# Layer 0's modulation sums moved out of the expert loop into the projection, the merge and the key stage

### What is the reference?

```python
def modulation(cond, w_mod_l, b_mod_l):
    m = jax.nn.silu(cond) @ w_mod_l + b_mod_l          # (1024) @ (1024, 6144), f32
    return jnp.split(m[:, None, :], 6, axis=-1)

def trunk_layer(...):                                  # run for l = 0, 1
    sh1, sc1, g1, sh2, sc2, g2 = modulation(cond, w_mod_l, b_mod_l)
    h = rms_norm(x, norm1_l) * (1 + sc1) + sh1
    qa, ka, va, qb, kb, vb, gb, qc, kc, vc, mg = split_proj(h @ w_in_l)
    ...                                                # three mixers: oa, ob, oc
    x = x + g1 * merge_out(mg, merge_heads(oa), ob, merge_heads(oc), wbr_l, wout_l)
    h2 = rms_norm(x, norm2_l) * (1 + sc2) + sh2
    x = x + g2 * peer(h2, pwq_l, psk_l, pu_l, pv_l)    # 16384 experts, 8 heads, top 16
```

### What does the change do?

`LATE_STEPS`, the modulation steps beside the projection of layer 0, grow from three parts to four (27 to 36 steps). Four parts of layer 1 (36 steps) are summed beside the units of layer 0's merge, two steps a turn, in a ring of four rows. The last two parts (18 steps) are taken at the end of the key stage of layer 0 by TensorE alone: a matmul of the condition, copied to all columns, with each block of `w_mod`. The expert loop keeps none of this work. The 16 bias transfers of layer 0 move from SyncE in the first norm to GpSimd at the start of the projection.

```diff
-LATE_STEPS = modulation_steps([(0, part) for part in (2, 3, 4)])
-EXPERT_STEPS = modulation_steps([(1, part) for part in range(6)] + [(0, 5)])
+LATE_STEPS = modulation_steps([(0, part) for part in (2, 3, 4, 5)])
+MERGE_STEPS = modulation_steps([(1, part) for part in (0, 1, 3, 4)])
+MERGE_RING = 4
+KEY_STEPS = modulation_steps([(1, 2), (1, 5)])
+KEY_RING = RAW * UNIT // D
 # norm, SyncE
-                if first:
-                    expand_biases(sp, b, a, l)
 # norm, TensorE (second norm of layer 0), and a copy of pm into b.cols[1][:, 2:4] on VectorE
+                if mix:
+                    for i, place in enumerate(merge_places(b)[2:]):
+                        last = sum_columns(pe, b, pm[:, i * KD:i * KD + KD], place)
 # project, GpSimd
+                if l == 0:
+                    expand_biases(pool, b, a, l)
 # merge
-        pieces = [0, 1] if l == 0 else []
+        pieces = [(gate, c) for gate in range(2) for c in range(2)] if l == 0 else []
+        first_step = 2
+        steps = MERGE_STEPS if l == 0 else []
+        turns = len(merge_units()) + OUT_AHEAD - first_step
+        beside_units = {first_step + i: range(len(steps) * i // turns, len(steps) * (i + 1) // turns)
+                        for i in range(turns)}
 # merge, SyncE
+                    for step in beside_units.get(n - RAW + 2, ()):
+                        load_modulation(sp, a, rows, steps, step, next_in, next_used)
 # merge, VectorE
+                    for step in beside_units.get(n, ()):
+                        if step == 0:
+                            dve.wait_ge(reordered, 1)
+                        add_modulation(dve, b, rows, merge_places(b), steps, step, next_in, next_used)
 # merge, TensorE, at unit 12
+                        pe.wait_ge(next_used, 2 * MOD_STEPS)
+                        for i, place in enumerate(merge_places(b)[:2]):
+                            last = sum_columns(pe, b, pc[:, (2 + i) * KD:(3 + i) * KD], place)
 # key_scores, SyncE
+                for n in range(len(KEY_STEPS)):
+                    if n < KEY_RING:
+                        wait_split(sp, PH - RAW + n * D // UNIT)
+                    load_modulation(sp, a, rows, KEY_STEPS, n, gate_in, gate_used)
 # key_scores, ScalarE, before choice.keep
+                for i in range(2):
+                    act.wait_ge(gate_used, MOD_STEPS * (i + 1))
+                    act.activation(b.gate[1][:, i, :], sums[i][:, :, :].rearrange("p c n -> p (c n)"), ACT.Copy)
 # key_scores, TensorE, after the last score
+                for n, (i, _, _, k) in enumerate(KEY_STEPS):
+                    pe.wait_ge(gate_in[n % KEY_RING], 16 * (n // KEY_RING + 1))
+                    for c in range(2):
+                        if k < KD:
+                            last = pe.matmul(sums[i][:, c, :], condition[:, k, :], rows[:, n % KEY_RING, cs], ...)
+                        else:
+                            last = pe.matmul(sums[i][:, c, :], b.ones[0:1, :], rows[0:1, n % KEY_RING, cs], ...)
+                    last.then_inc(gate_used, 1)
+                pe.wait_ge(gate_kept, 2)
                 choice.turn(pe, b)
 # experts
-                    if s + 3 in turn_of:
-                        load_modulation(sp, a, raw, steps, turn_of.index(s + 3), landed, used)
-                    if s in turn_of:
-                        add_modulation(dve, b, raw, sums, steps, turn_of.index(s), landed, used)
-                        sum_everywhere(pe, b, pg[:, n % 2, :], sums[:, i, c * 512:c * 512 + 512]).then_inc(piece, 1)
```

More of the change, by code:

```diff
@@ L288, in add_modulation @@
     rows = slice(0, P) if k < KD else slice(0, 1)
-    src, dst = raw[rows, n % ring, :], sums[rows, i, :]
+    src, dst = raw[rows, n % ring, :], sums[i][rows, :]
     dve.wait_ge(landed[n % ring], 16 * (n // ring + 1))
@@ L312, in sum_everywhere, with late_places, merge_places @@
     return pe.matmul(out, b.ones[:, :], sums, start=True, stop=True, skip_group_check=True)
-LATE_STEPS = modulation_steps([(0, part) for part in (2, 3, 4)])
-EXPERT_STEPS = modulation_steps([(1, part) for part in range(6)] + [(0, 5)])
+LATE_STEPS = modulation_steps([(0, part) for part in (2, 3, 4, 5)])
[3 more added lines that the diff above has]
+KEY_RING = RAW * UNIT // D
+def late_places(b):
+    return [b.late_sums[:, 0, :], b.late_sums[:, 1, :], b.late_sums[:, 2, :], b.gate[0][:, 1, :]]
+def merge_places(b):
+    return [b.late_sums[:, 1, :], b.late_sums[:, 2, :], b.gate[1][:, 0, :], b.gate[1][:, 1, :]]
 FIRST_STEPS = modulation_steps([(0, 0), (0, 1)])
@@ L397, in norm @@
         own = ps[:, 2 * (NQ - 1):2 * NQ, :].rearrange("p c n -> p (c n)")
+        if first or mix:
+            pm = ctx.enter_context(psum(nc, "ps_cols", [P, 512], F32))
         if first:
-            sums = b.late_sums[:, 0:2, :]
-            pm = ctx.enter_context(psum(nc, "ps_cols", [P, 512], F32))
+            sums = [b.late_sums[:, i, :] for i in range(2)]
         with stage(nc, "squared", "dve_done", "rooted", "scaled", "turned", "h_done", "hi_done", "lo_done",
@@ L495, in _ @@
                     low(j)
+                if mix:
+                    dve.wait_ge(summed, 1)
+                    link(dve.tensor_copy(b.cols[1][:, 2:4, :], pm[:, 0:2 * KD].rearrange("p (i k) -> p i k", i=2)))
             @block.tensor
@@ L524, in _ @@
                         pe.wait_ge(used, MOD_STEPS * (i + 1))
-                        last = sum_columns(pe, b, pm[:, i * KD:i * KD + KD], sums[:, i, :])
+                        last = sum_columns(pe, b, pm[:, i * KD:i * KD + KD], sums[i])
+                    last.then_inc(summed, 1)
+                if mix:
+                    for i, place in enumerate(merge_places(b)[2:]):
+                        last = sum_columns(pe, b, pm[:, i * KD:i * KD + KD], place)
                     last.then_inc(summed, 1)
@@ L623, in _ @@
                     for step in late[n - 2] if 2 <= n < 2 + len(late) else ():
-                        add_modulation(dve, b, rows, b.late_sums, LATE_STEPS, step, late_landed, late_used)
+                        add_modulation(dve, b, rows, late_places(b), LATE_STEPS, step, late_landed, late_used)
                     if n >= 3 and n % 2:
@@ L1330, in merge @@
             pg = ctx.enter_context(psum(nc, "ps_gate", [P, 512], F32))
-        pieces = [0, 1] if l == 0 else []
+        pieces = [(gate, c) for gate in range(2) for c in range(2)] if l == 0 else []
[4 more added lines that the diff above has]
+                        for i in range(turns)}
+        if l == 0:
+            rows = ctx.enter_context(sbuf(nc, "next_rows", [P, MERGE_RING, D]))
         second = b.mg[:, :, :].rearrange("p t n -> p (t n)")
@@ L1344, in merge @@
         with stage(nc, "high", "split", "multiplied", "gated", "joined", "merged", "turned", "hi_done", "lo_done",
-                   "columns", "columns_kept", "piece", "piece_kept", "reordered", also=landed) as (
+                   "columns", "columns_kept", "piece", "piece_kept", "reordered", "next_used",
+                   *[f"next_in{j}" for j in range(MERGE_RING)], also=landed) as (
                 high, split, multiplied, gated, joined, merged, turned, hi_done, lo_done, columns, columns_kept, piece,
-                piece_kept, reordered), nc.Block() as block:
+                piece_kept, reordered, next_used, *next_in), nc.Block() as block:
             @block.sync
@@ L1380, in _ @@
                     if 1 <= n <= len(pieces):
-                        c = pieces[n - 1]
+                        gate_n, c = pieces[n - 1]
                         act.wait_ge(piece, n)
-                        act.activation(b.gate[l][:, 0, c * 512:c * 512 + 512], pg[:, :], ACT.Copy).then_inc(piece_kept, 1)
+                        act.activation(b.gate[l][:, gate_n, c * 512:c * 512 + 512], pg[:, :], ACT.Copy)\
+                            .then_inc(piece_kept, 1)
                     if n % R3 == 0 and n >= R3:
@@ L1414, in _ @@
                         join(n // R3 - 1)
+                    if n == 14 and l == 0:
+                        dve.wait_ge(columns, 2)
+                        dve.tensor_copy(b.cols[1][:, 0:2, :], pc[:, 2 * KD:4 * KD].rearrange("p (i k) -> p i k", i=2))\
+                            .then_inc(columns_kept, 1)
+                    for step in beside_units.get(n, ()):
+                        if step == 0:
+                            dve.wait_ge(reordered, 1)
+                        add_modulation(dve, b, rows, merge_places(b), steps, step, next_in, next_used)
                 for g in first_half:
@@ L1431, in _ @@
                             last = sum_columns(pe, b, pc[:, i * KD:i * KD + KD], second[:, i, :])
+                        last.then_inc(columns, 1)
+                    if n == 12 and l == 0:
+                        pe.wait_ge(next_used, 2 * MOD_STEPS)
+                        for i, place in enumerate(merge_places(b)[:2]):
+                            last = sum_columns(pe, b, pc[:, (2 + i) * KD:(3 + i) * KD], place)
```

(50 more changed lines are left out.)

### What does the profiler show before the change?

The page is one execution under the profiler, slowest core; times in us unless marked ns, Lnnn a source line. Parts: engine busy times, 40 slices in busy tenths (PEclk is TensorE's granted clock), DMA queues, the critical chain, the costliest instruction groups (busy, mean ns, idle before and its releaser), DMA issues. The chain is left out here.

```text
span 2104.5 us, 24624 instructions; the slowest of 8 cores (2057.7 to 2104.5 us)
## 1 busy us (share of the span) xinstructions
PE 1670.1 (79%) x8748; PEld 1352.7 (64%) x8748; DVE 1403.3 (67%) x2374; ACT 826.9 (39%) x1252; POOL 263.8 (13%) x234
## 2 busy tenths in 40 slices
PE   2689779968257598899988989989979768655987
PEld 2577557858256597787877878878858656442332
DVE  5486754547987575778777778778755557695343
ACT  2223644433079653344444444444443355421001
POOL 0060110015000000000000000000004020034553
PEclk9989869988678899999999999999989978886999
DMA  8694334544005999999999999999446328515997
GB/s 263 189 270 151 87 113 164 175 77 87 1 1 160 205 245 235 235 240 240 237 231 228 236 237 241 228 228 216 112 136 203 128 92 271 185 67 168 313 314 257
DMA packets 267289, 392.67 MB, mean 187 GB/s; under 512 B 27073, under 2 KB 176865, under 8 KB 267041
## 3 DMA queue, kind: packets, MB, share of 16 engines
q1 hardware_dynamic: 219409, 320.32, 60.2%
q0 software_dynamic: 15120, 55.06, 7.8%
q10 hardware_dynamic: 32640, 15.74, 4.0%
HBM read 371.43 MB, written 21.71 MB: 187 GB/s over the span
## 5 line engine op out<-in xcount | busy, mean ns | idle before, releaser
L230 PE MATMUL ps_act<-h_hi,u_hi 128*128 128x256 f32 x1024 | 304.0, 297 | 84.9 <-DVE u_lo L2305 84.7
L231 PE MATMUL ps_act<-h_lo,u_hi 128*128 128x256 f32 x1024 | 293.4, 287 | 0.0
L232 PE MATMUL ps_act<-h_hi,u_lo 128*128 128x256 f32 x1024 | 293.2, 286 | 0.0
L244 ACT ACTIVATE w_high<-w_raw 128x2048 fp32r<-128x2048 f32 x93 | 177.9, 1915 | 279.0 <-PE proj_acc L232 130.5
L254 DVE TENSOR_TENSOR w_low<-w_raw,w_high 128x2048 fp32r<-128x2048 f32 x86 | 204.3, 2386 | 106.4 <-ACT w_high L244 69.3
L230 PEld LDWEIGHTS ps_act<-h_hi,u_hi 128*128 128x128 f32 x1024 | 199.7, 195 | 112.7 <-DVE u_lo L2305 107.2
L2270 ACT ACTIVATE w_hi<-gates_tile 128x256 fp32r<-128x256 f32 x128 | 53.4, 417 | 415.4 <-DVE gates_tile L2315 373.5
L231 PEld LDWEIGHTS ps_act<-h_lo,u_hi 128*128 128x128 f32 x1024 | 199.9, 195 | 5.5 <-issue 3.1
L254 POOL TENSOR_TENSOR w_low<-w_raw,w_high 128x2048 fp32r<-128x2048 f32 x7 | 33.7, 4815 | 1337.1 <-ACT w_high L244 1337.1
L230 PE MATMUL expert_acc<-v_hi,w_hi 128*128 128x512 f32 x512 | 200.9, 392 | 0.1
L231 PE MATMUL expert_acc<-v_lo,w_hi 128*128 128x512 f32 x512 | 200.7, 392 | 0.0
(11 more groups left out here) (348 smaller groups left out, 3418.0 us busy)
## 6 DMA issues: line engine op xcount, KB each, us to landing
w_raw<-w_in_in SPq DMA_DIRECT2D x64, 1024.0 KB, 9.5
gates_tile<-peer_u_in SPq DMA_DIRECT2D x512, 128.0 KB, 11.3
gates_tile<-peer_v_in SPq DMA_DIRECT2D x128, 512.0 KB, 16.1
gates_tile_later<-w_mod_in SPq DMA_DIRECT2D x56, 512.0 KB
gates_tile<-gate_scratch ACTq DMA_DIRECT2D x120, 128.0 KB, 10.7
late_rows<-w_mod_in SPq DMA_DIRECT2D x24, 512.0 KB
w_raw<-w_branch_in SPq DMA_DIRECT2D x12, 1024.0 KB, 7.6
proj<-w_mod_in SPq DMA_DIRECT2D x16, 512.0 KB, 8.1
```

What stands on the lines that cost most here:

```text
L230: pe.matmul(out, ah, bh, start=first, stop=False, skip_group_check=True)
L231: pe.matmul(out, ah, bl, start=False, stop=False, skip_group_check=True)
L232: return pe.matmul(out, al, bh, start=False, stop=last, skip_group_check=True)
L244: act.activation(b.whi[:, n % b.spl, :], b.wraw[:, raw, :], ACT.Copy).then_inc(high, 1)
```

### What were the times without the change?

| what | value |
|---|---|
| time, median of 3 runs (lowest to highest) | 2105.78 us (2098.2 to 2108.93) |
| the profiled execution: span of the slowest core, core 5 | 2104.5 us |
| spans of the other cores | 2057.7 to 2089.4 us |
| TensorE, VectorE, ScalarE, GpSimd busy | 79%, 67%, 39%, 13% |
| `w_mod` loads: in the expert loop, projection, first norm | 56, 24, 16, of 512 KB each |
| issue to landing of a `w_mod` load in the expert loop, median | 22.2 us |
| multiply-add step on VectorE in the expert loop | 49 x 1284 ns |
| matmul against ones, 128x512 f32, in the expert loop (two for a piece) | 28 x 590 ns |
| last query keys on VectorE to the expert weights (`slots_t`) kept | 550 to 592 us |

### What did the forecast say?

The prediction took DMA to hold layer 0's expert loop from turn 14 on. The loop's gain of 88 us, less 11 for the projection, 13 for the merge and 4 for the key stage, gave 2046 us, between 2018 and 2076 us.

### Did it help?

Run time went down by 2.3%.

The kernel takes 2050.93 us after the change (median of 4 runs, 2042.59 to 2060.1) against 2106.61 us before: ratio 0.9765, 95% interval 0.9732 to 0.9798. The profiled execution after spans 2040.8 us on its slowest core, core 7; before it was 2104.5 us on core 5.

The account below looks back on a forecast made before the run.

Parts of the forecast that it names:

- the loop was held by DMA: Layer 0's expert loop: from turn 14 on DMA holds it, engines at 1.08 with 241 GB/s; VectorE waits for `w_mod` blocks.
- a turn would then take 5.6 to 5.7 us: Expert loop after the change: 5.5 us a turn by TensorE, but 1.18 MB of loads a turn keeps it slightly slower.
- The gain of 88 us: Layer 0's expert loop, 808 us for 128 turns before, gets 88 us shorter at 5.6 to 5.7 us a turn.
- the projection would pay 11 us: Layer 0's projection, nearly full on DMA with VectorE 87% busy: 4.2 MB more cost up to 16 us, 11 taken.
- they change nothing of note: Layer 0's bias transfers, moved from SyncE to GpSimd: claimed to have no notable effect; no time was given to them.
- the merge would pay 13 us: Layer 0's merge: 36 VectorE steps of 1.28 us, about 300 GB/s of traffic, delayed splits and added column sums cost 13 us.
- the key stage would pay 4 us: Layer 0's key stage: 36 matmuls, 42 us, hide mostly behind VectorE's choice of experts; 4 us stick out.

### Why was the prediction nearly right, and which term missed?

The main cause of the measured outcome is the traffic taken out of layer 0's expert loop. That loop took 787 us on the median core before (809 us on the slowest) and 711 us on all cores after. With the modulation loads alone, nothing consuming them, it took 766 us, 55 us more than without any; with the VectorE steps and the sums by TensorE but only four loads it took 735 us, 24 us more. The two add up to 79 us against 76 us measured for both. So the bytes of `w_mod`, and not the work on them, held the loop for most of that time.

- That the loop was held by DMA, and not by VectorE's steps: right. With only four of the loop's modulation loads but all its steps the kernel took 2048.24 us, ratio 0.9746, within the interval of the kernel after. Over the loop the DMA share fell from 1.01 to 0.90 with the change, and a 128 KB `peer_u` block lands 6.1 us after its issue instead of 11.6 us. The steps in the middle of the loop left TensorE idle for 3 us of 500 at most. The other 24 us are, on the median core, some 7 us in which TensorE stood because VectorE waited for the very first block (11.2 us on core 7, where VectorE waited 16.2 us), some 2 us of slow matmuls behind that stop, and some 12 us of matmuls against ones, an estimate from their spacing of 0.43 us; the idle time in the middle of the loop is the rest.
- That a turn would then take 5.6 to 5.7 us, since the remaining loads need 214 GB/s, close to what the full queues gave: too careful. It took 5.55 us, TensorE busy for 710.85 of 711 us. The full engines had carried 235 to 244 GB/s of the mixed traffic (by core, 850 to 1350 us), and the 212 GB/s left put them at 0.90. The gain of 88 us was forecast from the loop of core 5, 809 us, the longest of the eight. Against that loop the gain was 98 us, 10 more than forecast; on the median core, whose loop had taken 787 us, it was 76 us, 12 less.
- That the projection would pay 11 us: it ends 8 us later on the median core and 11 us between the two slowest. Without its nine added steps it ends 13 us earlier than after the change and the kernel takes 2030.17 us. Whether the bytes or VectorE's waits for them cost this is open. The bias transfers on GpSimd let the projection start 17 us earlier, but with them back on SyncE the kernel takes 2049.14 us, so that they change nothing of note was right.
- That the merge would pay 13 us: this term was mis-sized most among the costs. It paid 15 us, and another 7 us ran out behind it, 22 us in all. The reasons given were splits delayed by VectorE, 300 GB/s of traffic and the added sums; the stretch behind the merge was not in the sum. Leaving 32 of the 36 loads out changed nothing (2048.96 us), so the traffic was no part of it. Leaving the steps out as well (2036.63 us) gave 10 us of the two stages back, 7 of them behind the merge, where four steps stood ahead of the last join, VectorE's last multiplication of a gate with a branch. The remaining 12 to 13 us stay with TensorE's new sums and gate pieces. No run without them was made; the trace without the steps shows 36 more matmul records than before the change (528 against 492), TensorE busy for 119.1 us against 110.7 us (core 0), and a stop of 3.02 us behind ScalarE's copy of a gate piece, with matmuls at half the rate after it. The prediction took VectorE's load in per cent and did not ask where in the order of each engine the new work stands.
- That the key stage would pay 4 us: it paid nothing. The 72 matmul records of the condition, priced at 42 us by a duration of 590 ns each, take 33 us, since each starts 0.46 us after the last although it lasts 0.59 us. They fill 575 to 608 us on TensorE, which waited 48.2 us for VectorE's choice of experts there before and still waits 15.0 us.

The forecast was 88 - 11 - 13 - 4 = 60 us less. The measured terms read 76 - 8 - 22 - 0 = 46 us on the median core, and about 98 - 11 - 23 - 0 = 64 us between the two slowest cores of the profiled executions; between the medians of all runs it is 55.7 us. So the time came this close in part by luck. Between the slowest cores, a gain taken 10 us too small cancels costs taken 7 us too small (34 against 28 us). On the median core the gain was taken 12 us too large, and the sum misses by 14 us.

These are the waits of the key stage, before (537 to 593 us) and then after (573 to 626 us):

```profile
PE ps_slots L1596 <- DVE slots L1631: 48.2, 2, 46.1
ACT exps L1602 <- DVE exps L1645: 30.4, 2, 16.0
```

```profile
ACT exps L1654 <- DVE exps L1697: 29.1, 2, 16.0
PE ps_slots L1648 <- DVE slots L1683: 15.0, 2, 12.8
```

### What carries over to other kernels?

Where DMA holds a stage, the engine whose wait is named is only the one that asks; take traffic out and the wait goes, take the asker out and another load's wait takes its place. A DMA share near 1 does not settle whether DMA holds it: with four modulation loads the loop ran at 1.00 with TensorE busy for 545.94 of 550 us. The time to landing told the two apart here: from 850 to 1350 us, 128 KB blocks took 11 to 14 us by core in the two loops that DMA held, and 5 to 8 us in the two that TensorE held. Work moved into a stage with idle share is priced by its place in each engine's program order: four steps ahead of a stage's last join cost 7 us, while 72 matmul records in a gap of 48 us cost nothing. Price a kernel of many cores both on the slowest and on the median core: here the same loop gained 98 us by the one and 76 us by the other, and which core is slowest changes from run to run.

### What did the runs show of the hardware?

- The eight cores' expert loops differed by 30 us (779 to 809 us) while the DMA share was 1.01 over the loop (core 5) and 1.08 in its middle (all cores), and by 0.4 us once it was 0.90 over the loop (core 7).
- In the merge without its VectorE steps (core 0), TensorE ran at the 2.4 GHz level (granted clock 1.00, 128x512 matmuls 0.23 us apart), stood idle for 3.02 us, and came back at the 1.2 GHz level (granted clock 0.53 from 348.7 to 352.3 us, matmuls 0.43 us apart) for eight matmuls. Behind the same stop of 3.02 us in the kernel after (core 7), some five matmuls still ran 0.23 us apart and the fall came at 353.5 us. The Trainium skill, "TensorE: Matmul & The Clock Gate", section "Wait — 56ns, not 53.3ns?", gives 426.7 ns and 215.7 ns from start to start for 512 columns at the two levels; the trace agrees with the first (349.33 to 349.75 us), and shows 0.23 us for the second.
- With the 16 bias transfers on SyncE, the DMA engines move 67 GB/s for 17 us ahead of the projection, at a share of 0.29 (core 0 with them put back; 60 to 73 GB/s by core from 55 to 67 us). With them on GpSimd the last 16 us ahead of it, 35 to 51 us, show 269 to 300 GB/s at 0.90 to 0.99:

```profile
55.00:72.00 17.00, 0.04 (x1) 0.07 (x1) 0.00 (x0) 0.06 (x1) 0.00 (x0) 1.00 0.29 67
```
